# Input projection, QKV and the scan's convolution in one pass over the token tiles

### What is the reference?

```python
def hybrid_layer(x, ...):                      # one core: x is 2048 x 1024
    h = rms_norm(x, ln_mix_g)
    proj = h @ w_in                            # 1024 x 1968
    c_q, c_kv, k_pe, z, xbc, dt_raw = split(proj)   # 256, 128, 32, 512, 1024, 16
    # attention: 8 heads, 96 = 64 + 32 rotary, values of 64
    q = rms_norm(rope(rms_norm(c_q) @ w_uq))   # norms per head of 96
    k, v = rms_norm(c_kv) @ w_ukv, with the shared k_pe as rotary part of k
    attn = rms_norm(softmax(q k^T / sqrt(96)) v)
    # scan: depthwise convolution of 5 taps over tokens, silu, split in x, B, C
    xs, B, C = split(silu(conv(xbc) + conv_b))
    dt = softplus(dt_raw + dt_bias)            # forward and backward
    y = ssd_scan(xs, dt_f, B, C) + flip(ssd_scan(flip(xs), ...)) + d_skip * xs
    ssm = rms_norm(y * silu(z))                # two groups of 256
    x = x + concat([attn, ssm]) @ w_out
    return x + square(relu(rms_norm(x, ln_mlp_g) @ w_mlp_up)) @ w_mlp_down
```

### Which lines change?

Stage 3 is gone. A step s of the new stage 1 works on tile s's latents, tile s-1's Q, K, V and z, and, from step 4 on, two of the 32 pieces (128 channels by 512 tokens) of x, B, C and two pieces of convolution; 21 steps in all. Tiles of x are loaded as float32 and normalised by VectorE, with a reciprocal square root of small integer and float32 operations, and then transposed by TensorE through PSUM. hT2 holds only 8 tiles. z and the convolved x, B, C are written to DRAM and read back, x and B by DMA transposes, when attention begins. The set-up of the scan lies inside attention's steps. SBUF is laid out by hand, so that w_out and the first blocks of the MLP weights are loaded from the end of attention on. The diff, cut to its core (Qtm, Ktm, Vt, the attention, the scan and the MLP keep their operations):

```diff
-    def sp1():
-        for s in range(-4, NT + 6):
-            t = s + 4
-            if t < NT:
-                Y.wait_ge(d_xb[t % NXB], 16 * (t // NXB + 1))
-                Y.dma_start_transpose(out=hT[:, :, tk(t)], in_=xb[t % NXB][:]).then_inc(d_hT[t % NXB], 16)
...
-    def pe3():
-        T.wait_ge(v_mixE, 8)
-        for t in range(NT):
-            if t == 0:
-                T.wait_ge(g_wB, 8)
-            if t >= 2:
-                T.wait_ge(a_z, t - 1)
-            for dc in range(8):
-                ins = T.matmul(psZ[t % 2][:], lhsT=hT[:, dc, tk(t)], rhs=wB[:, dc, 0:512], start=dc == 0, stop=dc == 7)
-            ins.then_inc(p_z, 1)
...
-                    for dc in range(8):
-                        ins = T.matmul(psX[n % 2][:], lhsT=wB[:, dc, 512 + cc * 128:512 + (cc + 1) * 128],
-                                       rhs=hT[:, dc, j * 512:(j + 1) * 512], start=dc == 0, stop=dc == 7)
-                    ins.then_inc(p_x, 1)
...
-def pool5():
-    G.wait_ge(v_mixS, NT)
-    G.dma_start(out=wup0[:], in_=w_up_d[:, 0:512].rearrange("(c p) f -> p c f", p=128)).then_inc(d_wup[0], 16)
-    G.dma_start(out=wdn0[:], in_=w_dn_d[0:512, :].rearrange("(c p) n -> p c n", p=128)).then_inc(d_wdn[0], 16)
...
+zsc = nc.dram_tensor("zsc", [S, 512], BF16, kind="Internal").ap()
+xsc = nc.dram_tensor("xsc", [1024, S], BF16, kind="Internal").ap()
...
+LAST = NT + 4
+def zi(s):
+    return s - 1 if 0 <= s - 1 < NT else None
+def xi(s, odd):
+    n = 2 * (s - 4) + odd
+    return n if 0 <= n < 32 else None
+def ci(s, odd):
+    n = 2 * (s - 4) if not odd else 2 * (s - 5) + 1
+    return n if 0 <= n < 32 else None
...
+def pool_set():
+    for dc in range(8):
+        G.dma_start(out=wA[:, dc, 0:416], in_=w_in_d[dc * 128:(dc + 1) * 128, 0:416]).then_inc(d_wA, 16)
+    G.dma_start(out=wA[:, :, 416:432], in_=w_in_d[:, 1952:1968].rearrange("(c p) n -> p c n", p=128)).then_inc(d_wA, 16)
...
+    for dc in range(8):
+        G.dma_start(out=wz[:, dc, :], in_=w_in_d[dc * 128:(dc + 1) * 128, 416:928]).then_inc(d_wz, 16)
+    for dc in range(8):
+        G.dma_start(out=wX[:, dc, :], in_=w_in_d[dc * 128:(dc + 1) * 128, 928:1952]).then_inc(d_wX, 16)
...
+def sp1():
+    for t in range(2):
+        Y.dma_start(out=xin[t][:], in_=x_d[tk(t), :]).then_inc(d_xin[t], 16)
+    for s in range(-1, LAST + 2):
+        t = s + 3
+        if 2 <= t < NT:
+            Y.wait_ge(v_xn, t - 1)
+            Y.wait_ge(a_xs, t - 1)
+            Y.dma_start(out=xin[t % 2][:], in_=x_d[tk(t), :]).then_inc(d_xin[t % 2], 16)
...
+        for n in (ci(s - 1, 1), ci(s - 1, 0)):
+            if n is not None:
+                g, cc = divmod(n, 8)
+                lo = 2 if g == 0 else 0
+                Y.wait_ge(a_c, n + 1)
+                Y.dma_start(out=xsc[cc * 128:(cc + 1) * 128, g * 512 - 2 + lo:g * 512 + 510], in_=xst[n % 4][:, lo:512]).then_inc(d_xs[n % 4], 16)
+        t = zi(s - 1)
+        if t is not None:
+            Y.wait_ge(a_z, t + 1)
+            Y.dma_start(out=zsc[tk(t), :], in_=zst[t % 2][:]).then_inc(d_z[t % 2], 16)
+    Y.wait_ge(a_F, 8)
+    with nc.allow_non_contiguous_dma(reason="two tokens a channel"):
+        Y.dma_start(out=xsc.rearrange("(c p) t -> p c t", p=128)[:, :, S - 2:S], in_=xsF[:]).then_inc(d_xsF, 16)
...
+    def x_unit(n):
+        g, cc = divmod(n, 8)
+        if n == 0:
+            T.wait_ge(v_wX, 8)
+        bank_free("X", n)
+        for dc in range(8):
+            ins = T.matmul(bank("X", n)[:], lhsT=wX[:, dc, tk(cc)], rhs=hT2[:, dc, g % 2 * 512:g % 2 * 512 + 512], start=dc == 0, stop=dc == 7)
+        ins.then_inc(p_X, 1)
+    def c_unit(n):
+        g, cc = divmod(n, 8)
+        if n == 0:
+            T.wait_ge(v_diag, 1)
+        T.wait_ge(v_raw, n + 1)
+        bank_free("C", n)
+        for k in range(5):
+            ins = T.matmul(bank("C", n)[:], lhsT=diag[:, k, cc, :], rhs=raw[:, cc, k:k + 512], start=k == 0, stop=k == 4)
+        ins.then_inc(p_C, 1)
+    for s in range(LAST + 1):
+        t = s - 1
+        if 0 <= t < NT:
+            T.wait_ge(v_cn, t + 1)
+            if t > 0:
+                T.wait_ge(a_V, t)
+            for c in range(3):
+                ins = T.transpose(psCT[:, tk(c)], cn[t % 2][:, tk(c)], ident_b[:])
+            ins.then_inc(p_cT, 1)
+        if s < NT:
+            T.wait_ge(v_xn, s + 1)
+            if s > 0:
+                T.wait_ge(a_hT, s)
+            for dc in range(8):
+                ins = T.transpose(psT[:, tk(dc)], xn[s % 2][:, tk(dc)], ident_b[:])
+            ins.then_inc(p_xT, 1)
+        n = xi(s, 0)
+        if n is not None:
+            x_unit(n)
+        t = s - 1
+        if 0 <= t < NT:
+            c_ = cT[t % 2]
+            if t == 0:
+                T.wait_ge(v_wq, 3)
+            T.wait_ge(v_cT, t + 1)
+            if t > 0:
+                T.wait_ge(v_qn, t)
+                T.wait_ge(v_Kn, t)
+            for (lo, hi) in ((0, 512), (512, 768)):
+                for c in range(2):
+                    ins = T.matmul(psQ[:, lo:hi], lhsT=c_[:, c, :], rhs=wuq[:, c, lo:hi], start=c == 0, stop=c == 1)
+            ins.then_inc(p_Q, 1)
+            wkv = wukv[:].rearrange("p (h d) -> p h d", d=128)
+            T.matmul(psK[:].rearrange("p (h d) -> p h d", d=64), lhsT=c_[:, 2, :], rhs=wkv[:, :, 0:64],
+                     start=True, stop=True).then_inc(p_K, 1)
+            T.matmul(psV[:].rearrange("p (h d) -> p h d", d=64), lhsT=c_[:, 2, :], rhs=wkv[:, :, 64:128],
+                     start=True, stop=True).then_inc(p_V, 1)
+        if s < NT:
+            if s == 0:
+                T.wait_ge(v_wA, 8)
+            T.wait_ge(a_hT, s + 1)
+            if s > 0:
+                T.wait_ge(v_kd, s)
+                T.wait_ge(v_cn, s)
+            for dc in range(8):
+                ins = T.matmul(psL[:], lhsT=hT2[:, dc, ht(s)], rhs=wA[:, dc, :], start=dc == 0, stop=dc == 7)
+            ins.then_inc(p_L, 1)
+        n = ci(s, 1)
+        if n is not None:
+            c_unit(n)
+        t = zi(s)
+        if t is not None:
+            if t == 0:
+                T.wait_ge(v_wz, 8)
+            bank_free("Z", t)
+            for dc in range(8):
+                ins = T.matmul(bank("Z", t)[:], lhsT=hT2[:, dc, ht(t)], rhs=wz[:, dc, :], start=dc == 0, stop=dc == 7)
+            ins.then_inc(p_z, 1)
+        n = ci(s, 0)
+        if n is not None:
+            c_unit(n)
+        n = xi(s, 1)
+        if n is not None:
+            x_unit(n)
...
+    for s in range(-2, LAST + 1):
+        if 0 <= s < NT:
+            A.wait_ge(p_xT, s + 1)
+            if s == 0:
+                A.wait_ge(a_rope, 1)
+            A.copy(hT2[:, :, ht(s)], psT[:].rearrange("p (c k) -> p c k", k=128)).then_inc(a_hT, 1)
+        t = s + 2
+        if t < NT:
+            A.wait_ge(d_xin[t % 2], 16 * (t // 2 + 1))
+            if s >= 0:
+                A.wait_ge(v_h, s + 1)
+            A.activation(xn[t % 2][:], xin[t % 2][:], AF.Square, scale=D ** -0.5, accum_out=vb[s % 2][:, 0:1]).then_inc(a_xs, 1)
+        t = s - 1
+        if 0 <= t < NT:
+            A.wait_ge(p_Q, t + 1)
+            if t > 0:
+                A.wait_ge(v_redq, t)
+            A.activation(scrq[:], psQ[:, 0:768], AF.Square, scale=96 ** -0.5).then_inc(a_sq, 1)
+            A.wait_ge(p_K, t + 1)
+            if t > 0:
+                A.wait_ge(v_redk, t)
+            A.activation(scrk[:], psK[:], AF.Square, scale=96 ** -0.5).then_inc(a_sk, 1)
+            A.wait_ge(p_V, t + 1)
+            A.copy(Vt[:, t, :, 0:64], psV[:].rearrange("p (h d) -> p h d", d=64)).then_inc(a_V, 1)
+        if 0 <= s < NT:
+            A.wait_ge(p_L, s + 1)
+            A.activation(scrl[:, 0:256], psL[:, 0:256], AF.Square, scale=256 ** -0.5, accum_out=vb[s % 2][:, 1:2])
+            A.activation(scrl[:, 256:384], psL[:, 256:384], AF.Square, scale=128 ** -0.5, accum_out=vb[s % 2][:, 2:3])
+            A.activation(scrl[:, 384:416], psL[:, 384:416], AF.Square, scale=96 ** -0.5, accum_out=kpsb[:, s:s + 1]).then_inc(a_ls, 1)
+        if s < 0:
+            continue
+        n = ci(s, 1)
+        if n is not None:
+            c_act(n)
+        t = zi(s)
+        if t is not None:
+            A.wait_ge(p_z, t + 1)
+            if t >= 2:
+                A.wait_ge(d_z[t % 2], 16 * (t // 2))
+            A.activation(zst[t % 2][:], bank("Z", t)[:], AF.Silu).then_inc(a_z, 1)
+        n = ci(s, 0)
+        if n is not None:
+            c_act(n)
...
+    def raw_evac(n):
+        g, cc = divmod(n, 8)
+        if n == 0:
+            V.wait_ge(g_pad, 1)
+        if g > 0:
+            V.wait_ge(p_C, n - 8 + 1)
+            v_then(V.tensor_copy(raw[:, cc, 0:4], raw[:, cc, 512:516]))
+        V.wait_ge(p_X, n + 1)
+        V.tensor_copy(raw[:, cc, 4:516], bank("X", n)[:]).then_inc(v_raw, 1)
+    for s in range(-2, LAST + 1):
+        if s == 0:
...
+        t = s - 1
+        if 0 <= t < NT:
+            V.wait_ge(p_cT, t + 1)
+            V.tensor_copy(cT[t % 2][:].rearrange("p c k -> p (c k)"), psCT).then_inc(v_cT, 1)
```

(285 more changed lines are left out.)

1381 lines of the change are left out of this document (486 added, 895 removed).

### Where does the old version spend its time?

The page is one execution under the profiler, slowest core; times in us unless marked ns, Lnnn a source line. Parts: engine busy times, 40 slices in busy tenths (PEclk is TensorE's granted clock), DMA queues, the critical chain, the costliest instruction groups (busy, mean ns, idle before and its releaser), DMA issues.

```text
span 1334.1 us, 23752 instructions; the slowest of 8 cores (1325.7 to 1334.1 us)
## 1 busy us (share of the span) xinstructions
PE 1076.6 (81%) x7578; PEld 531.4 (40%) x7578; DVE 528.0 (40%) x876; ACT 584.2 (44%) x1269; POOL 385.9 (29%) x479
## 2 busy tenths in 40 slices
PE   1555469789999889897873327979999999999998
PEld 0222134344444334445771103534444444444443
DVE  2166641531111112323786653534261542614426
ACT  0143369779898833125893443641202112021120
POOL 6155543630000010002455430023315234152240
PEclk9688669989899989998995558989999999999999
DMA  9866523300000000004000007442122321232006
GB/s 134 97 98 100 88 41 48 49 2 2 2 2 2 2 1 0 1 0 64 2 2 1 1 0 158 127 81 46 32 33 44 53 32 32 33 47 49 1 1 252
DMA packets 76758, 58.75 MB, mean 44 GB/s; under 512 B 53728, under 2 KB 64224, under 8 KB 76640
## 3 DMA queue, kind: packets, MB, share of 16 engines
q0 software_dynamic: 20912, 27.76, 14.4%
q1 hardware_dynamic: 55728, 29.48, 10.1%
HBM read 64.01 MB, written 8.39 MB: 54 GB/s over the span
## 4 chain that ended last, share of the span: by engine, by line
PE 65%; ACT 8%; DVE 8%; issue 7%; POOL 5%; DMA 4%; SPq 2%; DVEq 0%; ACTq 0%; POOLq 0%
PE p_psU L1194 17%; PE p_psD L1206 17%; PE p_ps_o L521 8%; PE p_ps_l L511 8%; PE p_psX L706 4%; PE p_psC L697 3%; PE p_psZ L673 2%; POOL s_yg L1049 2%; ACT s_PT L563 2%; DMA s_xt<-x 1%; SPq L203 1%; DVE s_x L1135 1%; ACT s_scr L1118 1%; ACT s_scr L954 1%; DMA s_wA<-w_in 1%
## 5 line engine op out<-in xcount | busy, mean ns | idle before, releaser
L1224 DVE TENSOR_TENSOR s_x<-s_x,p_psD 128x512 f32<-128x512 f32 x256 | 175.9, 687 | 269.3 <-PE p_psD L1206 269.2
L563 ACT ACTIVATE s_PT<-p_ps_l 128x512 bf16<-128x512 f32 x512 | 254.5, 879 | 24.8 <-PE p_ps_l L511 22.2
L1215 ACT ACTIVATE s_rl<-p_psU 128x512 bf16<-128x512 f32 x128 | 76.4, 597 | 343.9 <-PE p_psU L1194 339.9
L1194 PE MATMUL p_psU<-s_hT,s_wup 128*128 128x512 bf16 x1024 | 224.2, 381 | 1.9 <-DVE s_hT L1130 1.9
L1206 PE MATMUL p_psD<-s_wdn,s_actT 128*128 128x512 bf16 x1024 | 222.3, 379 | 0.0
L511 PE MATMUL p_ps_l<-s_QT,s_KT 96*128 96x512 bf16 x512 | 198.9, 392 | 9.7 <-DMA s_QT<-s_Qtm 9.7
L1181 POOL TENSOR_TENSOR s_actT<-s_rl 128x512 bf16<-128x512 bf16 x128 | 132.9, 1039 | 121.7 <-ACT s_rl L1215 116.6
L521 PEld LDWEIGHTS p_ps_o<-s_Vt,s_PT 128*128 128x128 bf16 x2048 | 102.3, 98 | 133.2 <-issue 129.6
L521 PE MATMUL p_ps_o<-s_Vt,s_PT 128*128 128x65 bf16 x2048 | 148.3, 196 | 3.6 <-ACT s_PT L563 1.5
L1194 PEld LDWEIGHTS p_psU<-s_hT,s_wup 128*128 128x128 bf16 x1024 | 100.7, 98 | 124.0 <-issue 4.6
L1206 PEld LDWEIGHTS p_psD<-s_wdn,s_actT 128*128 128x128 bf16 x1024 | 100.0, 98 | 121.0
(11 more groups left out here) (213 smaller groups left out, 1445.8 us busy)
## 6 DMA issues: line engine op xcount, KB each, us to landing
s_xt<-x SPq DMA_DIRECT2D x16, 512.0 KB, 3.6
s_wup<-w_up POOLq DMA_DIRECT2D x8, 1024.0 KB, 10.8
s_wdn<-w_dn POOLq DMA_DIRECT2D x8, 1024.0 KB, 9.6
out<-s_x SPq DMA_DIRECT2D x16, 512.0 KB, 2.7
s_xb<-x POOLq DMA_DIRECT2D x16, 256.0 KB, 8.3
s_wB<-w_in POOLq DMA_DIRECT2D x8, 256.0 KB, 13.1
s_wo<-w_out POOLq DMA_DIRECT2D x8, 256.0 KB, 10.0
s_wB<-w_in POOLq DMA_DIRECT2D x8, 128.0 KB, 5.6
```

Source lines behind the costliest of these rows:

```text
L563: A.activation(PT[i % NPT][:], ps_l[i % NPL][:], AF.Exp, scale=96 ** -0.5).then_inc(a_E, 1)
L1194: ins = T.matmul(psU[iu % 4][:], lhsT=wup[sl][:, dc, tk(fc)], rhs=hT[:, dc, tb * 512:(tb + 1) * 512], start=dc == 0, stop=dc == 7)
L1215: A.activation(rl[iu % 2][:], psU[iu % 4][:], AF.Relu).then_inc(a_rl, 1)
L1224: V.tensor_tensor(x1[:, t, cs], x1[:, t, cs], psD[n % 4][:], ALU.add).then_inc(v_acc, 1)
```

### How long did it take before?

| what | value |
|---|---|
| device time, median of 3 | 1333.66 us |
| the profiled execution's span, slowest core | 1334.1 us |
| spans of the 8 cores | 1325.7 to 1334.1 us |
| mean granted TensorE clock of that core | 0.905 |
| busy: PE / DVE / ACT / POOL | 81% / 40% / 44% / 29% |
| shares of the chain that ended last: PE / ACT / DVE / issue / POOL / DMA | 65% / 8% / 8% / 7% / 5% / 4% |

### Faster or slower?

New time over old: 0.9468, so faster.

The changed kernel takes 1264.97 us, median of its runs, against 1334.81 us for the kernel before, measured beside it. The ratio is 0.9468, 95% interval 0.9439 to 0.9497: 5.3% faster, about 71 us.

What follows compares the result with a forecast made beforehand. VectorE, with the loop through ScalarE's squares, was taken as the new bound of stage 1. The sum was 1334 - 22 (stages) - 10 (MLP weights) = 1302 us, with ramp overlap 1299 likeliest, 1265 to 1332 in 8 of 10 cases.

Steps and rivals of the forecast that it cites:

- where stage 1 ended before: End of the old stage 1, put at 162 us, when the last transpose of Q lands.
- what the change replaces: Old stage 1 to 162 us plus stage 3 and the scan's set-up, 145.4 us: together 307 us.
- The new stage: The joined stage 1 with its hand-over through DRAM: attention begins at 285 us, saving 22 us of the 307.
- The bound: In a full new step, VectorE with the loop through ScalarE's squares, 12.8 us, against 10.6 us of TensorE work.
- first steps: Four opening steps of the new stage 1, which also scale weights and build the diagonals, end at about 90 us.
- twelve steps: The full steps of the new stage 1, at 12.8 us each: 154 us.
- last step, tail and hand-over: End of the new stage 1: one step without latents 10 us, four tail steps 24, hand-over through DRAM 7.
- The small operations: Some nine serial VectorE operations of the new square root in each step, about 0.25 us each, with waits between them.
- The strongest way to the slower side: New stage 1: ScalarE and VectorE loop not overlapping between steps, 15.5 us a step, adds 43 us, about 1342 us; slower had chance 0.1.
- Attention: Its DMA reads and the added scan set-up were taken to cost nothing to 3 us.
- The early load of MLP weights: Leaves stage 5's x tiles alone, whose second load took 12.3 us on the path; counted as 10 us saved.

### Why was the prediction wrong: the direction held, the gain was twice as large?

The prediction named 1299 us, 35 us less than before, and 1265 us at the least. Measured are 1264.97 us, with a ratio of 0.9468 (0.9439 to 0.9497), about 70 us less: at the very edge of the range, and twice the gain.

**The main cause of the gain** is that the matmuls of the former stage 3 now run in the steps of latents, Q, K and V, in time that TensorE had spent waiting. Stage 1, stage 3 and the scan's set-up took 324.6 us; the joined stage takes 268.9. With the same kernel but z, x, B, C and the convolution put behind those steps, attention began at 379.2 us, 110 us later, and the kernel took 1371.78 us, 1.028 of the kernel before. So the joining itself is worth 110 us, and the rest of the new front half gives back 55 of them. Of the 110 us, 26 are the clock: with 34 filler matmuls in each unjoined step, which compute nothing that is used, the granted clock there rose from 0.62 to 1.00 and attention began at 352.8 us. The remaining 84 us are, by subtraction, the stage 3 matmuls that no longer take time of their own, less some 1 us a step, because a joined step takes 12.1 us and one with filler 11.0 us. The Trainium skill, page "TensorE: Matmul & The Clock Gate", section "What's actually happening", says that the default state is the slow clock and that activity releases it; the 0.62 without and 1.00 with filler agree with that.

**The step that failed: where stage 1 ended before.** The prediction put that at 162 us, at the landing of what it took for the last transpose of Q, and so counted 307 us for what the change replaces. But that was the transpose of an earlier tile; the last one follows in the same chain of waits, kernel before:

```profile
175.81 3.07 DMA s_QT<-s_Qtm
...
179.24 1.01 PE p_ps_l L511 x2
```

Attention's first matmul started at 179.24 us. This misreading alone hid 17.2 us of gain.

**The new stage was estimated 16 us too long**, 285 us for 268.9. The bound was named rightly: VectorE with the loop through ScalarE. Taking three 0.18 us operations of VectorE's reciprocal square root out of each step made the kernel 16 us faster (1247.02 us), and TensorE then came onto the chain. The sizes were each a little high: first steps until 90 us, measured 86.8 to the first x matmul; 12.8 us a step for twelve steps, measured 12.1, which is half of the miss; 41 us for the last step, tail and hand-over, measured about 37. The small operations were taken at 0.25 us each with waits between them and start 0.28 us apart, so the estimate was not too high there; which of the others it overrated is not known. The strongest way to the slower side, a loop that does not overlap from step to step and takes 15.5 us, did not come.

**Attention was taken to cost nothing to 3 us more, and got 9.8 us shorter** (13.0 us by the median of the eight cores). The term that the prediction had put at nothing was a wait of the old kernel. GpSimd's scaling of wB, the weights of z, x, B and C, held three of VectorE's four normalising operations at 4.37 us instead of 0.48, just where attention waits for it at the end of the first quarter. One more wait in the old kernel, which moved that scaling by some 16 us, brought 13 to 15 us by itself (1320.7 us, 0.989 of the kernel before), and its attention then took 281.5 us in the median of the cores. The changed kernel and the four other versions of it that ran have medians of 282.0 to 284.2 us, which leaves some 0.5 to 3 us for the added set-up and the reads of z, x, B and C from DRAM; no run took these two apart. The Trainium skill, page "SBUF — State Buffer", section "Who interferes with whom", says that a VectorE operation in a two-port mode and GpSimd exclude each other for a whole instruction, and counts tensor_scalar among those that can enter one. The rows agree: 4.37 us is about one GpSimd operation of 4.15 us.

**The early load of MLP weights** was counted at 10 us. With the weights loaded late again the changed kernel took 1270.91 us, 5.9 us more, and scan and output projection 6.5 us more in the median of the eight cores, so the term was some 4 us too large. The wait of 12.3 us was real, and 11.08 us of it came back in that run, but without it TensorE's projection matmuls take about half of its place on the chain. Scan and output projection together got only 4.6 us shorter than before; what costs the other 2 us was not tried.

The terms add up on the slowest core: 22.4 us predicted for the stages, plus 17.2 and 16.1 us, are the measured 55.7; with 9.8 us of attention and 4.6 of scan and projection, less 0.6 in the MLP, 69.5 us.

**What stays open** is why the front half without the joining is slower than the old one, 379.2 us for 324.6, and 352.8 with filler. The old kernel's steps took 6.9 us in the mean (ScalarE's sixteen squares of Q start from 64.0 to 166.8 us), with two PSUM buffers for Q and the norms of the latents gathered four tiles at a time; the new ones have one buffer and a chain of nine small operations for each tile. That these cost time is shown for three of them; the shares of the rest were not tried.

### What carries over to other kernels?

Where one stage leaves TensorE idle behind a loop of other engines and a later one is bound by TensorE, interleave them in one instruction order, even if the step of the first gets longer: here stage 1 grew by 89.6 us, and 145.4 us of a stage of its own went away. Read the end of a stage from the first instruction of the next, not from the landing of a transfer that can belong to an earlier tile. Compare a stretch over all eight cores before putting a price on it, because the slowest core showed only 9.8 of the 13 us that attention got shorter. Before work is moved to an idle GpSimd, look at what VectorE does in that time, because 34 us of GpSimd work (8 operations of 4.3 us) off the path cost 13 us on it.

### What did the runs show that I had not expected?

- Useless matmuls paid for themselves. With 34 of 512 columns added to each of the unjoined steps the mean step fell from 12.9 to 11.0 us and attention began 26 us earlier, as the granted clock went from 0.62 to 1.00.
- Taking 7.3 us of matmuls and two moves out of PSUM from a step made it longer: 12.1 us in the mean joined, 12.9 us unjoined.
- A VectorE operation of 0.48 us took 4.37 us beside a GpSimd operation of 4.15 us, while VectorE's multiplications out of PSUM in the same stretch kept their 0.68 us.
